# Decode convolution: the tap products run on VectorE in the fifth page of a sequence instead of on GpSimd

### What is the reference?

```python
D_CONV, CONV_WIDTH, DEC_BATCH, DEC_SEQ = 512, 31, 8, 8
...
buf_s = jnp.concatenate([state_conv[l].astype(glu_s.dtype), glu_s], axis=1)
...
def _conv_module(buf, conv_w, conv_b, ln_g, ln_b):
    y = lax.conv_general_dilated(buf, conv_w[:, None, :], window_strides=(1,), padding='VALID',
                                 dimension_numbers=('NWC', 'WIO', 'NWC'),
                                 feature_group_count=D_CONV) + conv_b
    return jax.nn.silu(_layernorm(y, ln_g, ln_b))
```

### Which lines change?

GpSimd no longer makes tap products and no longer waits for `q_ss`, `k_ss`, `glu` and `s_sum`. VectorE makes the product of a chunk itself in the fifth page (`b == 4`) of sequences 0, 1, 3 and 5, behind that page's `taps`. The sum stays in the eighth page and has no semaphore any more. GpSimd keeps `rope_squares` (128x256) in every sequence.

```diff
-            pool.wait_ge(S("q_ss"), NC)
-            pool.wait_ge(S("k_ss"), NC)
-            pool.wait_ge(S("glu"), CC)
-
-            def tap_products(c):
-                pool.tensor_tensor(s_prod.rearrange("p (s q) j -> p s q j", s=DEC_B), windows(c),
-                                   cw[:, 0:W * CC].rearrange("p (j c) -> p c j", c=CC)[:, bass.ds(c, 1), :].unsqueeze(1)
-                                   .broadcast_to([128, DEC_B, DEC_T, W]), ALU.mult).then_inc(S("s_prod"), 1)
-            tap_products(0)
-
             pool.wait_ge(S("rows_ev"), 1)
...
             with pool.Fori(0, 3) as i:
                 rope_squares(2 * i + 1, 1, False)
-                pool.wait_ge(S("s_sum"), i + 1)
-                tap_products(i + 1)
                 rope_squares(2 * i + 2, 0, False)
...
                     taps(4 * n + b // 2, b % 2)
+                    if chunk is not None and b == 4:
+                        tt(s_prod.rearrange("p (s q) j -> p s q j", s=DEC_B), windows(chunk),
+                           cw[:, 0:W * CC].rearrange("p (j c) -> p c j", c=CC)[:, bass.ds(chunk, 1), :].unsqueeze(1)
+                           .broadcast_to([128, DEC_B, DEC_T, W]), ALU.mult)
                     if chunk is not None and b == 7:
-
-                        dve.wait_ge(S("s_prod"), chunk + 1)
                         dve.tensor_reduce(acc[:, bass.ds(chunk, 1), SEQ:T].rearrange("p a b -> p (a b)"), s_prod,
-                                          X_AXIS, ALU.add).then_inc(S("s_sum"), 1)
+                                          X_AXIS, ALU.add)
                     dve.drain()
```

### What did one profiled run look like?

How to read it: one execution, slowest core, us unless ns; L and a number is a source line. 1 busy time by engine, 2 the same in 40 slices (tenths; PEclk the granted TensorE clock), 3 DMA queues, 4 the chain that set the end, 5 groups by cost and what they waited for, 6 DMA issues and landing times.

```text
span 1557.4 us, 20115 instructions
## 1 busy us (share of the span) xinstructions
PE 1451.7 (93%) x6981; PEld 683.9 (44%) x6982; DVE 485.7 (31%) x1078; ACT 241.0 (15%) x545; POOL 63.7 (4%) x74
## 2 busy tenths in 40 slices
PE   5996899997897999999999999999999999999997
PEld 3654556564544344344344334434344344434433
DVE  2146665664325131131131221221121221221212
ACT  1122333332410011011011101110011101110110
POOL 2013110101210000000000000000000000000000
PEclk9998999999898999999999999999999999999999
DMA  8014111210431799999889999999997899998642
GB/s 294 24 40 144 31 31 38 53 31 14 169 159 55 300 420 418 419 420 420 342 333 403 420 421 419 418 421 420 416 422 312 333 421 416 421 421 326 274 157 92
DMA packets 98200, 431.75 MB, mean 277 GB/s; under 512 B 19098, under 2 KB 27605, under 8 KB 65396
## 3 DMA queue, kind: packets, MB, share of 16 engines
q1 hardware_dynamic: 96862, 429.61, 68.9%
q0 software_dynamic: 688, 1.20, 0.3%
q10 hardware_dynamic: 622, 0.59, 0.1%
HBM read 429.51 MB, written 2.23 MB: 277 GB/s over the span
## 4 chain that ended last, share of the span: by engine, by line
PE 81%; DMA 6%; DVE 4%; SPq 3%; ACT 2%; issue 2%; DVEq 2%; ACTq 1%
PE bank L510 77%; DMA arena<-in_b_gate_up_dram 5%; PE bank L513 4%; SPq L327 2%; ACT arena L1046 1%; DVE arena L1284 1%; DMA arena<-in_w_in_dram 1%; SPq L331 1%; DMA arena<-in_conv_w_dram 1%; SPq L354 1%; DVE m L1284 1%; DVE m L1488 0%; DVEq L1553 0%; DVEq L1422 0%; DVE arena L1287 0%
## 5 line engine op out<-in xcount | busy, mean ns | idle before, releaser
L510 PE MATMUL bank<-arena 128*64 128x512 f32 (+8 forms) x5768 | 1306.6, 514 | 30.6 <-ACT arena L1046 20.8
L510 PEld LDWEIGHTS bank<-arena 128*64 128x64 f32 (+2 forms) x5768 | 576.2, 158 | 723.3 <-issue 649.2
L1287 DVE TENSOR_SCALAR arena<-bank 128x512 f32<-128x512 f32 (+1 forms) x74 | 47.0, 676 | 764.3 <-PE bank L510 764.3
L1046 ACT ACTIVATE arena<-bank 128x256 f32<-128x256 f32 (+3 forms) x264 | 121.6, 487 | 486.6 <-PE bank L510 259.1
L513 PE MATMUL bank<-cst,arena 128*128 128x128 f32 (+5 forms) x663 | 103.8, 288 | 39.8 <-DMA arena<-in_conv_w_dram 12.9
L513 PEld LDWEIGHTS bank<-cst,arena 128*128 128x128 f32 (+5 forms) x663 | 78.9, 147 | 78.0 <-issue 46.5
L1252 ACT ACTIVATE arena<-arena 128x512 f32<-128x512 f32 x36 | 22.7, 630 | 558.9 <-DVE arena L1287 558.9
L1284 DVE TENSOR_TENSOR arena<-arena,bank 128x512 f32<-128x512 f32 (+1 forms) x135 | 83.7, 676 | 23.6 <-PE bank L510 23.4
L1525 DVE TENSOR_REDUCE s<-arena 128x8 f32<-128x512 f32 x64 | 43.9, 686 | 78.7 <-ACT arena L1177 76.5
L510 PE MATMUL bank<-arena,cst 1*64 1x512 f32 (+4 forms) x308 | 45.0, 608 | 12.0 <-DMA arena<-in_b_gate_up_dram 7.0
L1518 DVE SCALAR_TENSOR_TENSOR arena<-arena,cw 128x256 f32<-128x256 f32 x128 | 55.8, 476 | 0.1
(11 more groups left out here) (169 smaller groups left out, 275.9 us busy)
## 6 DMA issues: line engine op xcount, KB each, us to landing
arena<-in_w_gate_up_dram SPq DMA_DIRECT2D x128, 2048.0 KB, 17.8
arena<-in_w_down_dram SPq DMA_DIRECT2D x64, 2048.0 KB, 14.0
arena<-in_cache_kv_latent_dram SPq DMA_DIRECT2D x64, 128.0 KB, 2.0
arena<-in_w_in_dram SPq DMA_DIRECT2D x2, 2048.0 KB, 18.0
arena<-in_w_out_dram SPq DMA_DIRECT2D x1, 4096.0 KB, 12.8
arena<-in_w_in_dram SPq DMA_DIRECT2D x2, 1344.0 KB, 9.8
arena<-in_w_uq_dram SPq DMA_DIRECT2D x1, 1152.0 KB, 9.1
arena<-in_x_prompt_dram SPq DMA_DIRECT2D x1, 1024.0 KB, 7.3
```

The source lines that it names most:

```text
L510: return pe.matmul(out, lhsT, rhs, start=a, stop=b)
L1046: return act.activation(out, in_, ACT.Copy)
L1287: return dve.tensor_scalar(out, a, s1, s2, op0, op1) if s2 is not None else dve.tensor_scalar(out, a, s1, None, op0)
```

### How fast was the old version?

| what | value |
|---|---|
| measured time, median of 3 | 1561.35 us |
| the profiled execution, its own time / its span | 1559.27 us / 1557.4 us |
| TensorE busy | 1451.7 us, 93% of the span |
| VectorE busy | 485.7 us, 31% |
| ScalarE busy | 241.0 us, 15% |
| GpSimd busy | 63.7 us, 4% |
| the 4 tap products on GpSimd (L464), start | 124.8, 164.9, 223.4, 280.1 us |
| one tap product, 128x1984 | 5.37 to 5.47 us |
| the sum of one over the taps, VectorE L1551, 128x1984 | 2.21 us |
| first 8 matmuls after TensorE's wait at 170.4 us / the same 8 at 175.5 us | 3.85 us / 2.33 us |
| granted TensorE clock, 164 to 172 us / 195 to 223 us | 0.92 / 1.00 |

### What happened to the run time?

Run time went down by 0.85%.

The kernel after takes 1548.55 us (median of 4 runs, 1547.49 to 1548.70), against 1561.47 us before (4 runs of the same comparison). The ratio is 0.9915 with a 95% interval of 0.9898 to 0.9933. That is 12.9 us less, somewhere between 10.5 and 15.9 us.

What follows compares the result with a forecast made beforehand. TensorE was taken to bound the decode sequences, standing still only for late short VectorE steps. The terms 4.0 + 3.2 + 1.5 + 1.5 + 1.5 = 11.7 us gave 1549.7 us, 8 times in 10 between 1546.5 and 1553.5.

Steps and rivals of the forecast that it cites:

- the hold that the prediction read from the trace: Decode sequences: two kinds of short VectorE steps run long exactly while GpSimd makes a tap product, and TensorE waits for them.
- The hold ahead of the first sequence: Before sequence 0: VectorE's 128x256 product takes 4.47 us beside GpSimd's, about 0.41 elsewhere; some 4.0 of TensorE's 11.71 us wait go.
- The hold in sequence 1: Last step of the maxima takes 3.43 us beside a tap product, 0.22 without; about 3.2 of TensorE's 3.69 us wait go.
- the one that put each of VectorE's products at 2.2 us, level again two pages later, at no cost: Added products 2.2 us each, estimated from the sum; sequence 0 falls about 1 us behind, recovers within two buffers, counted 0.
- Full clock behind that wait: Sequence 1, eight matmuls after the maxima wait: 3.85 us instead of 2.33 at granted clock 0.92; 1.5 us expected back.
- The holds in sequences 3 and 5: Last step of the maxima takes 1.79 and 1.77 us there; each holds TensorE about 1.5 us too long, expected back.
- VectorE's idle 5.48 us: Sequences 1, 3 and 5: VectorE waits for TensorE's extra 18 matmuls; the added products fall there and cost nothing.
- All of it was said to reach the end: All later work, the expert weights' first load included, hangs on the sequences' end, so the 11.7 us gain should pass through.
- The way to a slower kernel that was named: VectorE's product takes about 9 us, overrunning gap and sequence 0 by some 18 us: about 1568 us; chance of slower 0.03.

### Why was the prediction right in its sum, and where a step of it missed?

The prediction was 1549.7 us (1546.5 to 1553.5), and 1548.55 us were measured against 1561.47 us before.

The main cause is the hold that the prediction read from the trace: while GpSimd makes a tap product, VectorE can't run an instruction that has two inputs in SBUF, and the four products fell on moments at which TensorE waited for such an instruction. The prediction had the steps that run long and the product beside them; that it takes two SBUF inputs on VectorE and a reading GpSimd came from the runs. The cause is shown by putting the products back on GpSimd at their old places while VectorE keeps its own. The kernel then took 1561.73 us, a ratio of 0.9997 to the kernel before, and the two steps took 4.47 and 3.45 us again instead of 0.41 and 0.22. With fills of about the same length and the same waits in their place the two steps were short (0.41 and 0.22 us), and the kernel took 1553.69 us. That is 5.1 us above the kernel after: 1.3 us of it lie ahead of the maxima of sequence 6, where TensorE waits 0.79 us for another step of VectorE that a fill holds, and the rest lies behind them, where the granted clock was lower (0.74 against 0.84 in matched stretches of 10 us), for a reason that stays open. With the products on GpSimd but started in the fifth page it took 1551.54 us, so it is chiefly the moment of GpSimd's reading and not VectorE's making the product.

Point by point:

- The hold ahead of the first sequence was said to give 4.0 us. TensorE's wait shrank by 4.07 us (11.71 to 7.64), and the kernel with only that product moved took 1557.92 us against 1562.09. The 24 transposes behind the shorter wait also took 4.51 us instead of 5.33, a term that was not in the sum. It is not a firm one: with the same 7.65 us wait they took 5.33 us with GpSimd's products started in the fifth page, and 4.29 us behind the full 11.71 us wait when the products were put back.
- The hold in sequence 1 was said to give 3.2 us and gave 2.41 (3.69 to 1.28). Here a step missed: the one that put each of VectorE's products at 2.2 us, level again two pages later, at no cost. The product takes 3.8 us. In sequence 0, which has no gap, VectorE had 3.06 us of idle time before, from that place to its sum over the taps. By an estimate from that, a product of 2.2 us would have fitted, and one of 3.81 is about 0.75 us too long. The sum started 0.9 us later against TensorE's work, and TensorE's next wait grew by as much: with only the first product moved it was 4.56 us instead of 3.69. The prediction took the time of the sum over the same elements, but the sum reads neighbouring elements, and the product reads its taps 16 bytes apart. With neighbouring taps it took 2.22 us.
- Full clock behind that wait was said to give 1.5 us. The eight matmuls took 2.33 us instead of 3.85, which is 1.5 us, and with the transposes ahead of them 1.7. The granted clock from 164 to 172 us was 1.00 instead of 0.92. In the other five kernels the same eight took 2.33 us behind waits of 1.30 and 2.26 us, and 3.50, 4.40 and 4.43 us behind waits of 3.01, 4.56 and 4.57 us.
- The holds in sequences 3 and 5 were said to give 1.5 us each. They gave 3.2 us together, and TensorE doesn't wait there any more.
- In sequences 1, 3 and 5 the products were said to fit into VectorE's idle 5.48 us. They do, even at 3.8 us: 1.8 us are left.
- A further 0.65 us came from shorter waits in sequences 2, 4 and 6, a term that was not in the sum. It doesn't come from GpSimd's products having gone: these waits are 0.36 to 0.40 us in every other kernel that was run, also with the products put back, and 0.73, 0.52 and 0.51 only in the kernel before. What lengthens them there stays open.
- All of it was said to reach the end. From the norms ahead of the sequences to the maxima in sequence 6, 12.83 us went, and 12.9 us from the measured time. No later wait took anything back that these runs can show, though single executions differ by up to 4 us behind the stretch.

That the sum came within 1.2 us of the measured gain is in part luck. The 0.9 us lost by the mis-sized product was more than made up by two terms that the sum did not have, 0.8 us of the 24 transposes and 0.65 us of the shorter waits.

The way to a slower kernel that was named, a product of about 9 us, did not come about: 3.8 us is under half of it. With two products in a row, 6.1 us, the pair already overran the gap (VectorE had no idle time behind it), TensorE's wait in sequence 1 was 3.01 us, and one run took 1552.46 us.

### What carries over to other kernels?

An instruction of VectorE that is far longer than others of its shape, and that ends with an instruction of GpSimd, may be held by it: its own row looks busy, so look at both engines at the same moment, and ask whether both of its inputs lie in SBUF. Before work is moved off GpSimd, it is worth trying to start it in a gap of VectorE instead, which here gave 11.0 of the 12.8 us. And take the time of a moved instruction from one that reads with the same stride, not from one of the same size.

### What did the runs show of the hardware that was not expected?

- A stride of four fp32 columns in one input of a VectorE product of 128x1984 costs 1.6 us of 3.82 us; the same product with neighbouring columns takes 2.22 us.
- A fill by GpSimd, which reads nothing, leaves VectorE's steps with two SBUF inputs alone (0.41 and 0.22 us), but a `TENSOR_SCALAR` of 64x64 that started 0.02 us behind one took 1.78 us instead of 0.25.
- GpSimd's own product was never lengthened: 5.36 to 5.48 us in all fifteen of four kernels (before, with its products put back, with them started in the fifth page, and with only the first moved), whatever VectorE had waiting.
- How long matmuls run slow after a wait isn't fixed: behind waits of 7.64 to 7.68 us the same 24 transposes took 4.23, 4.51, 4.61, 4.75 and 5.33 us in five executions.
